# Stick-breaking query projections of an attention layer: weights split earlier, first projection ahead of the first scores, the next two in halves

## The edit

ScalarE copies the high parts of the first four query quarters right behind projection 2's read-out, and not behind the gates' exponential; projection 6 and the next two copies go ahead of the loop. On TensorE, projection 6 stands behind the compressed scores and ahead of the first score unit. Projections 7 and 8 are cut in halves, at u = 0, 1 and u = 2, 3. Projections 9, 10 and 11 stay whole at u = 4, 5 and 6. In the loop ScalarE copies the compressed probabilities ahead of its projection work.

```diff
-        PROJ_AT = {0: 6, 2: 7, 3: 8, 4: 9, 5: 10, 6: 11}
+        PROJ_AT = {0: (7, (0,)), 1: (7, (1,)), 2: (8, (0,)), 3: (8, (1,)), 4: (9, (0, 1)), 5: (10, (0, 1)),
+                   6: (11, (0, 1))}
+        PROJ_DONE = {u: n for u, (n, halves) in PROJ_AT.items() if 1 in halves}
...
             proj(2)
 
+            for r in range(4):
+                if r % 2 == 0:
+                    act.wait_ge(s["proj_psum"], 3 + r // 2)
+                split_high(U_QB, r)
+
             act.wait_ge(s["cmp_step"], CMP_STEP["inner"])
             act.activation(cmp_g, cmp_g, ACT.Exp, scale=-2.0 * GELU_A).then_inc(s["cmp_exp"], 1)
...
-            for r in range(4):
-                if r % 2 == 0:
-                    act.wait_ge(s["proj_psum"], 3 + r // 2)
-                split_high(U_QB, r)
             act.wait_ge(s["cmp_step"], CMP_STEP["shifted"])
             act.activation(cs, cs, ACT.Exp).then_inc(s["cmp_probs"], 1)
+            proj(6)
+            for r in (4, 5):
+                split_high(U_QB, r)
...
-                n = PROJ_AT.get(u)
-                if n in (6, 8, 10):
-                    proj(n)
-                if n in (6, 7, 8, 9):
-
-                    act.wait_ge(s["proj_psum"], n + 1)
-                    for r in (2 * n - 8, 2 * n - 7):
-                        split_high(U_QB, r)
                 if u == 0:
                     act.wait_ge(s["cmp_product"], CMP_PRODUCT["pT"])
                     act.activation(pcT, bank(3).rearrange("p (g t) -> p g t", g=2), ACT.Copy)\
                         .then_inc(s["cmp_pT_done"], 1)
+                n = PROJ_DONE.get(u)
+                if n in (8, 10):
+                    proj(n)
+                if n in (7, 8, 9):
+
+                    act.wait_ge(s["proj_psum"], n + 1)
+                    for r in (2 * n - 8, 2 * n - 7):
+                        split_high(U_QB, r)
                 act.wait_ge(s["nsa_pT"], u + 1)
...
-                if PROJ_AT.get(u) in (7, 9, 11):
-                    proj(PROJ_AT[u])
+                if PROJ_DONE.get(u) in (7, 9, 11):
+                    proj(PROJ_DONE[u])
...
-            def proj(n):
-                if n >= 2:
+            def proj(n, halves=(0, 1)):
+                if n >= 2 and 0 in halves:
                     pe.wait_ge(s["proj_odd" if n % 2 else "proj_even"], (n - 2) // 2 + 1)
...
                 elif n in (6, 7, 8, 9):
-                    for i in range(2):
+                    for i in halves:
...
-                last.then_inc(s["proj_psum"], 1)
+                if 1 in halves:
+                    last.then_inc(s["proj_psum"], 1)
...
             last.then_inc(s["cmp_product"], 1)
-
+            proj(6)
...
                 if u in PROJ_AT:
-                    proj(PROJ_AT[u])
-                    if PROJ_AT[u] in (7, 9, 11):
-                        free_units(1)
+                    proj(*PROJ_AT[u])
+                if PROJ_DONE.get(u) in (7, 9, 11):
+                    free_units(1)
```

More of the change, by code:

```diff
@@ L1647, in proj @@
                     high, low = half_parts(U_QB, n - 6)
-                    for t in range(TT):
+                    for t in halves:
                         last = three(b[:, t * 256:(t + 1) * 256], None, lambda k: x_hi[:, k, t * P:(t + 1) * P],
```

## The computation

```python
def nsa_stickbreak_mixer(h, w_in, w_out, pe_k, w1_k, w2_k, pe_v, w1_v, w2_v):
    parts = jnp.split(h @ w_in, list(np.cumsum(ATT_SPLIT_W)[:-1]), axis=-1)
    q_a, k_c, v_c, k_s, v_s, k_w, v_w, gate, q_b, k_b, v_b = parts
    ...
    o_cmp, sel_idx, sel_ok = nsa_compressed_and_select(
        q_a, nsa_compress(k_c, pe_k, w1_k, w2_k), nsa_compress(v_c, pe_v, w1_v, w2_v))
    o_sel, o_win = nsa_selected_and_window(q_a, k_s, v_s, k_w, v_w, sel_idx, sel_ok)
    o_a = gate[:, :, 0] * o_cmp + gate[:, :, 1] * o_sel + gate[:, :, 2] * o_win
    ...
    o_b = stick_breaking_attention(sbr(q_b), sbr(k_b), sbr(v_b))
    o = jnp.concatenate([o_a.reshape(b, s, NSA_Q_W).astype(h.dtype), o_b.astype(h.dtype)], axis=-1)
    return (o @ w_out).astype(h.dtype)
```

## The kernel as it stood

| | us |
|---|---|
| median of three runs (lowest, highest) | 814.69 (813.16, 815.17) |
| the profiled execution's own time | 813.61 |
| its span | 811.9 |
| TensorE busy | 647.5 (80%) |
| VectorE, ScalarE, GpSimd busy | 322.2, 219.8, 153.0 |
| bytes moved | 246.07 MB, mean 303 GB/s |

### Profiler output for the unedited kernel

The page is one execution under the profiler, slowest core; times in us unless marked ns, Lnnn a source line. Parts: engine busy times, 40 slices in busy tenths (PEclk is TensorE's granted clock), DMA queues, the critical chain, the costliest instruction groups (busy, mean ns, idle before and its releaser), DMA issues.

```text
span 811.9 us, 11769 instructions
## 1 busy us (share of the span) xinstructions
PE 647.5 (80%) x4874; PEld 445.6 (55%) x4874; DVE 322.2 (40%) x495; ACT 219.8 (27%) x475; POOL 153.0 (19%) x103
## 2 busy tenths in 40 slices
PE   7978897797896865775779988989889965865774
PEld 7967785696343313322259988979755413312321
DVE  5446456516122202201279999342442302201204
ACT  4425434342120100100144653463211100100102
POOL 6033422240000000000034588353100000000000
PEclk9987999999997978977999999998999978987979
DMA  9991226355989999999993535429748999999992
GB/s 298 275 378 55 104 105 270 124 229 234 366 357 421 424 420 421 424 421 420 407 367 115 207 115 198 173 105 401 286 179 357 421 421 423 421 421 422 421 421 100
DMA packets 61167, 246.07 MB, mean 303 GB/s; under 512 B 4400, under 2 KB 12800, under 8 KB 38592
## 3 DMA queue, kind: packets, MB, share of 16 engines
q1 hardware_dynamic: 59584, 242.33, 75.9%
q0 software_dynamic: 864, 2.39, 0.9%
q10 hardware_dynamic: 672, 0.68, 0.3%
HBM read 244.34 MB, written 1.05 MB: 302 GB/s over the span
## 4 chain that ended last, share of the span: by engine, by line
PE 44%; DMA 28%; DVE 14%; SPq 6%; ACT 4%; issue 4%; POOL 1%; ACTq 0%; DVEq 0%
DMA ring<-in_moe_w_down 19%; PE psum L1923 8%; DMA ring<-in_moe_w_up 7%; PE psum L1605 6%; PE psum L1971 5%; SPq L417 4%; PE psum L1614 3%; PE psum L1607 3%; PE psum L1916 3%; SPq L425 3%; PE psum L1609 2%; PE psum L1616 2%; DVE w_lo L344 2%; PE psum L1909 2%; DVE arena L1465 2%
## 5 line engine op out<-in xcount | busy, mean ns | idle before, releaser
L344 POOL TENSOR_TENSOR w_lo<-ring,w_hi 128x1024 fp32r<-128x1024 f32 x44 | 110.4, 2525 | 158.8 <-ACT w_hi L703 158.8
L1923 PE MATMUL psum<-arena,xT 128*32 128x512 f32 x512 | 70.0, 708 | 51.6 <-DMA arena<-in_moe_w_up 50.5
L1381 DVE TENSOR_TENSOR arena<-psum,arena 128x256 f32<-128x256 f32 x16 | 6.8, 425 | 236.7 <-ACT arena L902 236.7
L1923 PE MATMUL psum<-ring,xT 128*32 128x512 f32 x512 | 66.7, 680 | 36.1 <-DMA ring<-in_moe_w_up 34.6
L703 ACT ACTIVATE w_hi<-ring 128x1024 fp32r<-128x1024 f32 x64 | 64.9, 1051 | 77.5 <-PE psum L1614 43.8
L1923 PEld LDWEIGHTS psum<-arena,xT 128*32 128x32 f32 x512 | 17.3, 127 | 98.6 <-DMA arena<-in_moe_w_up 51.7
L1605 PE MATMUL psum<-x_hi,w_hi 128*128 128x256 f32 x256 | 65.8, 293 | 4.1 <-DVE q_lo L1100 1.3
L1909 PE MATMUL psum<-xT,arena 128*128 128x512 f32 x128 | 59.6, 610 | 7.6 <-issue 6.5
L898 ACT ACTIVATE arena<-psum 128x256 f32<-128x256 f32 x16 | 6.1, 384 | 218.1 <-PE psum L1923 218.1
L1971 PE MATMUL psum<-ring,arena 128*32 128x512 f32 x512 | 58.2, 594 | 8.6 <-DMA ring<-in_moe_w_down 8.6
L1916 PE MATMUL psum<-arena,xg 128*128 128x128 f32 x512 | 60.2, 276 | 5.2 <-DVE arena L1368 5.2
(11 more groups left out here) (298 smaller groups left out, 1096.8 us busy)
## 6 DMA issues: line engine op xcount, KB each, us to landing
ring<-in_moe_w_down SPq DMA_DIRECT2D x64, 1024.0 KB, 20.7
ring<-in_moe_w_gate SPq DMA_DIRECT2D x32, 1024.0 KB, 20.8
ring<-in_moe_w_up SPq DMA_DIRECT2D x32, 1024.0 KB, 22.1
arena<-in_moe_w_gate SPq DMA_DIRECT2D x32, 1024.0 KB, 25.5
arena<-in_moe_w_up SPq DMA_DIRECT2D x32, 1024.0 KB, 26.4
ring<-in_rec_w_in SPq DMA_DIRECT2D x16, 1024.0 KB, 12.6
ring<-in_att_w_in SPq DMA_DIRECT2D x8, 1024.0 KB, 11.3
ring<-in_att_w_out SPq DMA_DIRECT2D x4, 1024.0 KB, 9.3
```

What stands on the lines that cost most here:

```text
L344: eng.tensor_tensor(quarter_lo(base, r), quarter(base, r), quarter_hi(r).bitcast(F32), ALU.subtract)\
L1923: return pe.matmul(bank(3)[e * CAP:(e + 1) * CAP, :].rearrange("p (w f) -> p w f", w=2), gatheredT[:, k, e * CAP:(e + 1) * CAP], w, start= ...
```

## Measured

Slower: a run takes 1.0% more time than it did.

The changed kernel took 823.38 us (median of eight runs, 818.77 to 825.45) against 814.93 us for the kernel before (eight runs beside it): a ratio of 1.0101, with a 95% interval of 1.0075 to 1.0126. That is 8.45 us slower, where 8.5 us faster was forecast. The profiled execution took 824.28 us, its span is 822.6 us; TensorE is busy for 651.5 us, VectorE 325.0, ScalarE 219.6, GpSimd 152.8.

The account below looks back on a forecast made before the run. The prediction took attention up to 134 us as bound by a score-unit loop where TensorE, VectorE and ScalarE wait in turn; the fourth value product some 8.5 us earlier gave 814.7 - 8.5 = 806.2 us, range 801.5 to 811.0.

Parts of the forecast that it names:

- four copies of about 1 us fit there if the weights have landed: ScalarE before the inner exponential: its 11.57 us of idle time holds the four query copies that projection 6 needs.
- about 5.5 to 6 us: Attention loop: length of each of four steps, with a half-projection of 2.9 us, scores, product, transposes and VectorE's turn.
- the fourth product at 88 to 90 us: Attention loop on TensorE: the fourth value product comes then, some 8.5 us earlier than 98.45 us before.
- 8.5 us gained: Attention up to the fourth value product: some 8.5 us saved, nearly all reaching the end, 814.7 to 806.2 us.
- The halves: Projections 7 and 8 spread over u = 0 to 3: one half costs 2.9 us at the good clock.
- fill the wait: TensorE before the first score unit: projection 6 moves into its 3.72 us wait for the shifted compressed scores.
- the 62 us forecast: TensorE before the loop: projection 6 ends near 62 us, not 58.8, so the loop starts about 2.5 us later.
- pass to the end: After the attention: mix and expert loads follow it, so nearly all of the 8.5 us should reach the end.
- The way to slower that the prediction named: Before the inner exponential: late query weights block ScalarE, projection 6 delays first scores; about 817.5 us, slower at 0.04.

## Looking back

### Why the prediction was wrong

**The main cause.** The four copies moved ahead of the inner exponential of the compressed branch cost nothing that shows by themselves, but each releases a low split on GpSimd (the subtraction that gives a weight quarter its low part), and those splits meet the short VectorE chain that the exponential waits for. Three instructions on 60 elements went from 0.63 to 5.81 us, and the exponential from 49.4 to 54.7 us. With the copies alone moved, the kernel took 821.7 us against 814.8 us; with the whole change but GpSimd held until that chain is over, 816.0 us. So the collision accounts for about 7 of the 8.45 us by which the changed kernel is slower.

**The step that failed: "four copies of about 1 us fit there if the weights have landed".** That step placed the copies in ScalarE's idle time ahead of the inner exponential, and it counted only ScalarE. ScalarE had the room: the weights landed at about 44 us, the copies ended before 48 us, and with the same early copies but GpSimd held, the kernel was level with before (ratio 1.0011, 0.9988 to 1.0035). What was left out is who is released by the copies. GpSimd had waited 38.2 us for them before the change; 9.4 us of its work moved from a stretch where it delayed one VectorE instruction on the path (the subtraction at line 1174) and one off it (line 1220, 1.19 us) to a stretch where it delayed three in a row on the path. The slow subtraction was the warning in the trace of before:

```profile
56.68 2.10 DVE L1174 TENSOR_TENSOR arena<-arena 128x240 f32<-128x240 f32 x1
...
63.37 0.41 DVE L1223 TENSOR_TENSOR arena<-arena 128x240 f32<-128x240 f32 x1
```

It took 2.10 us with the splits beside it (53.85 to 63.31 us); another `TENSOR_TENSOR` on 240 elements right behind them took 0.41 us, and so did the subtraction itself in the changed kernel, without splits beside it.

**5.3 us grew to 7.1 us at the next station.** TensorE stood idle 5.29 us for the delayed chain, and its granted clock behind that was 0.50, the lower of its two levels (before the change it was 0.87 between 51.0 and 55.2 us); the 32 small matmuls of the compressed scores took 3.60 us and not 2.38. Their end moved from 55.1 to 62.2 us.

**The other step: steps of "about 5.5 to 6 us", the fourth product at 88 to 90 us, 8.5 us gained.** The prediction let the loop start near 62 us and reach the fourth value product in four such steps. Its own sum gives 84 to 86 us (62 plus four times 5.5 to 6), so 88 to 90 holds some 4 us that it does not name. The gain was not there even without the main collision. With GpSimd held until the exponential's chain was over, the first score unit and the four value products stood at these places (timeline):

```profile
62.41 0.71 PE L1728 MATMUL psum<-arena 64*128 64x128 f32 x8
...
78.35 1.12 PE L1754 MATMUL psum<-arena 128*64 128x128 f32 x8
...
86.27 0.66 PE L1754 MATMUL psum<-arena 128*64 128x128 f32 x8 [1.04 <-ACT arena L870]
...
91.83 0.66 PE L1754 MATMUL psum<-arena 128*64 128x128 f32 x8
...
99.45 1.12 PE L1754 MATMUL psum<-arena 128*64 128x128 f32 x8 [2.23 <-ACT arena L870]
```

Before the change, the first value product stood here:

```profile
74.45 1.02 PE L1746 MATMUL psum<-arena 128*64 128x128 f32 x8
```

The stretch lasted 37.0 us, where the forecast had 26 to 28 (from 62 to 88 or 90 us); the kernel before took 39.6 us there (58.8 to 98.45) with one projection more in it. The mis-sized term is the step: the four took 15.9, 7.9, 5.6 and 7.6 us. The first is the furthest off, since the compressed softmax, its transposes and the products of the compressed values lie in it, and the trace of before had it at 15.6 us (58.8 to 74.45), of which projection 6 took 7.0. The halves were priced right at the high clock, 2.9 us. Three things in the trace with GpSimd held stood in the forecast's way. VectorE's work met a pair of splits at score unit 0 (the softmax, 3.9 us and not 0.6) and again at unit 2 (the scaling, 3.3 us and not 0.85); before the change one such meeting lay on the loop's chain (the scaling of unit 1, 3.7 us). Between 72 and 84 us the granted clock was 0.58: the 16 products of the compressed values took 4.03 us there, 2.25 before, and a half-projection 4.2 us. And where projection 8 ends, ScalarE reads it out and copies two more quarters ahead of the transposed probabilities that TensorE waits for (96.6 to 99.4 us; before the change the same stood there, 95.4 to 98.4 us). These three were read from the trace; how much each is worth was not isolated, except that with the splits moved off the softmax too, the kernel took 815.5 us, no gain that shows: they then met the scaling of unit 0.

**What held.** Projection 6 does fill the wait: with GpSimd held it ended at 62.5 us, near the 62 us forecast, and at 63.8 us with GpSimd held at the compressed softmax too. What the attention loses does pass to the end: 9.4 us at the fourth block of expert weights, 10.8 us at the last down weights of that layer, 10.7 us between the profiled ends. The way to slower that the prediction named, ScalarE blocked by late weights ahead of the inner exponential, is not what happened: ScalarE did wait 6.1 us for the landing, and still had finished before VectorE needed it.

### What to carry to other kernels

Moving a producer earlier also moves everything it releases. Before pulling a copy into an engine's idle time, follow its semaphore to the next engine, and look at what runs beside that engine's work in the new place: here a short chain of VectorE instructions on the critical path lost 5.2 us to GpSimd instructions of 2.34 us. In the trace of before, one VectorE instruction that takes several times as long as its like (2.10 us against 0.41 us, both on 240 elements) marked such a neighbour.

### What the runs showed of the hardware

In these traces the wait is paid per instruction. Each VectorE instruction of 0.2 us in the exponential's chain lasted until a split had ended, and in a run of back-to-back splits each of the three dependent instructions waited anew: 1.27, 2.25 and 2.29 us beside splits of 2.34 us. The Trainium skill, page "SBUF — State Buffer", section "Who interferes with whom", states that the two engines share a port pair under an exclusive lock, and that a VectorE instruction with two SBUF inputs contends for it with a GpSimd instruction that reads SBUF. By the same section of the Trainium skill, `tensor_scalar` can contend too, in the modes that use both port pairs. The trace agrees: the `TENSOR_TENSOR` pair and the `TENSOR_SCALAR` between them were stretched, while a reduction in the changed kernel kept its 0.39 us beside the splits from 72.09 to 76.81 us:

```profile
72.46 0.39 DVE L1224 TENSOR_REDUCE arena<-arena 128x16 f32<-128x240 f32 x1
```

Splits held off one place were paid at another. With GpSimd held twice, the pair of splits stretched the scaling of unit 0 to 3.8 us in place of the softmax's 3.9 us, and the kernel stayed at 815.5 us.
